# The end of the expert stage: fillers, fetched rows and three additions by GpSimd

### Which function is being tuned?

```python
g_w, g_idx = lax.top_k(g_prob, 1)                      # one of 4 groups
e_w, e_idx = lax.top_k(softmax(e_sel), 2)              # two of its 4 experts
combine = sum(one_hot(expert_id, 16) * (g_w * e_w))    # (tokens, 16)
h = silu(einsum('nd,edf->nef', xt, w_gate)) * einsum('nd,edf->nef', xt, w_up)
y = einsum('nef,efd->nd', h * combine, w_down)
x = x + gate * y
```

### Which lines change?

TensorE loses the two fillers ahead of the last down halves, in both layers. The products of tile 1's gathered rows for the left half move from before the right down halves to behind them. In layer 1 tile 2's gathered rows for the right half are also summed by TensorE (four more matmuls), with two diagonal weight matrices `rw2` that VectorE makes during the last pair. VectorE's order changes: in layer 0 tile 0's right half comes ahead of `rows_summed(2)`; in layer 1 tile 1's left half comes ahead of it, `rows_summed(2)` covers only the left 512 columns, and tile 0's right half follows it. In layer 1 the additions to x of the left halves (of the last pair's part, one for each tile) are made by GpSimd, each when VectorE has made its product. All three stores wait for all three of them. The semaphore `root_done` is moved out of the per-layer set; `placed` counts 21 steps in layer 1.

```diff
-PLACED = LAST_WEIGHTED + 14
+PLACED = (LAST_WEIGHTED + 14, LAST_WEIGHTED + 13)
+POOLED = (13, 14, 19)
...
@@ SyncE, behind the experts of layer 1
                 sp.wait_ge(S[1]["added"], count * T + at_tile)
+                sp.wait_ge(x_pooled, count * T)
...
@@ TensorE, down of the last pair
                     if i == PAIRS - 1:
-                        keep_busy(2, 512)
                         pe.wait_ge(s["down_half"], at_pass[0] * 32 + 32)
...
                             first_halves(it)
-                            fetched_rows(0, False, True).then_inc(s["last_mm"], 1)
                             for e in range(2):
                                 weights_in(i, 4 + e)
...
-                def fetched_rows(half, start, stop):
+                def fetched_rows(t, half, start, stop):
...
-                    if half == 0:
-                        pe.wait_ge(s["rows1"], at_pass[0] * ROWS_IN[1] + ROWS_IN[1])
+                    pe.wait_ge(s[f"rows{t}"], at_pass[0] * ROWS_IN[t] + ROWS_IN[t])
                     for j, rows in enumerate((m["own"], second_rows[n])):
-                        done = mm(bank[LAST_BANKS[1][half]][:, :], m["rw"][:, j, :], rows[:, 1, here],
-                                  start=(start and j == 0), stop=(stop and j == 1))
+                        done = mm(bank[LAST_BANKS[t][half]][:, :], m["rw"][:, j, :] if t == 1 else m["rw2"][:, j, :],
+                                  rows[:, t, here], start=(start and j == 0), stop=(stop and j == 1))
...
                 def after(p):
 
+                    fetched_rows(1, 0, False, True).then_inc(s["last_mm"], 1)
                     pe.wait_ge(s["oe_ready"], p * (2 * PAIRS) + 2 * PAIRS)
                     last_pair(0, 1, True, True).then_inc(s["last_mm"], 1)
-                    last_pair(2, 1, True, True).then_inc(s["last_mm"], 1)
-                    fetched_rows(1, True, False)
+                    if n == 0:
+                        last_pair(2, 1, True, True).then_inc(s["last_mm"], 1)
+                    else:
+                        last_pair(2, 1, True, False)
+                        fetched_rows(2, 1, False, True).then_inc(s["last_mm"], 1)
+                    fetched_rows(1, 1, True, False)
                     last_pair(1, 1, False, True).then_inc(s["last_mm"], 1)
...
@@ VectorE, last pair
+                        if last and n == 1 and e == 0:
+                            dve.wait_ge(s["last_mm"], at_pass[0] * LAST_MM + 1)
+                            for j in range(2):
+                                v.tensor_scalar(m["rw2"][:, j, :], ident, m["hw"][:, j, 2:3], None, ALU.mult)
...
-                    def rows_summed(t):
+                    def rows_summed(t, here=slice(0, D)):
...
-                        if t == 2:
+                        if t == 2 and (n, half) != (1, 1):
                             await_step(step(v.tensor_tensor(other, other, last_pair, ALU.add)))
                             last_pair = other
-                        await_step(step(v.tensor_tensor(other, last_pair, gates[:, SIDE[t], here], ALU.mult)))
+                        gated = step(v.tensor_tensor(other, last_pair, gates[:, SIDE[t], here], ALU.mult))
+                        if (n, half) == (1, 0):
+                            assert gated == POOLED[t]
+                            return
+                        await_step(gated)
                         added = v.tensor_tensor(x[:, t, here], x[:, t, here], other, ALU.add)
...
                     rows_summed(0)
                     gated_rows(0)
                     last_added(0, 0)
-                    rows_summed(2)
-                    last_added(1, 0)
                     if n == 0:
                         last_added(0, 1)
+                        rows_summed(2)
                         next_norm(0, p)
+                        last_added(1, 0)
                         last_added(1, 1)
                         last_added(2, 0)
                         last_added(2, 1)
                     else:
+                        last_added(1, 0)
+                        rows_summed(2, slice(0, 512))
+                        last_added(0, 1)
                         last_added(2, 0)
-                        last_added(0, 1)
                         last_added(2, 1)
                         last_added(1, 1)
...
@@ GpSimd, collect, behind the gathers
+                    if n == 1:
+                        for t in range(T):
+                            pool.wait_ge(s["placed"], p * PLACED[n] + POOLED[t])
+                            g.tensor_tensor(x[:, t, 0:512], x[:, t, 0:512], second_rows[n][:, t, 0:512], ALU.add)\
+                                .then_inc(x_pooled, 1)
```

More of the change, by code:

```diff
@@ L215, in trunk @@
             "h_ready", "hT_done", "hT_ready", "oe_ready", "oe_out", "rows0", "rows1", "rows2",
-            "placed", "down_half", "root_done", "added", "wc_ready", "last_mm",
+            "placed", "down_half", "added", "wc_ready", "last_mm",
         )} for n in range(2)]
@@ L235, in trunk @@
         y_out = sem("y_out")
-        norm_act, norm_dve = sem("norm_act"), sem("norm_dve")
+        norm_act, norm_dve, root_done, x_pooled = sem("norm_act"), sem("norm_dve"), sem("root_done"), sem("x_pooled")
         LATE = 16 * 11
@@ L324, in trunk @@
         second_rows = [ring[SLOT_ORDER[n][0]][:, 0:T * D].rearrange("p (t d) -> p t d", t=T) for n in range(2)]
+        MOE["rw2"] = MOE["gw"][:, :, :, :].rearrange("p t e s -> p (t e s)")[:, 0:2 * P].rearrange("p (j q) -> p j q", j=2)
         MOE["diag"] = MOE["own"][:, 0, :].rearrange("p (b n) -> p b n", b=2)
@@ L434, in expert_weights @@
                         sp.wait_ge(S[n]["added"], p * T + (T - 1))
+                        if n == 1:
+                            sp.wait_ge(x_pooled, p * T)
                 elif n == 0:
@@ L805, in body @@
                     if last:
-                        pe.wait_ge(s["placed"], at_pass[0] * PLACED + LAST_WEIGHTED)
+                        pe.wait_ge(s["placed"], at_pass[0] * PLACED[n] + LAST_WEIGHTED)
                         for t in range(T):
@@ L1616, in next_norm @@
                 dve.wait_ge(norm_act, done * 2 + (2 * t + 2 if t == 0 else 2 * t))
-                v.reciprocal(stat[:, 0, 8 + t:9 + t], stat[:, 2, t:t + 1]).then_inc(S[0]["root_done"], 1)
-                dve.wait_ge(S[0]["root_done"], done + (1 if t == 0 else t))
+                v.reciprocal(stat[:, 0, 8 + t:9 + t], stat[:, 2, t:t + 1]).then_inc(root_done, 1)
+                dve.wait_ge(root_done, done + (1 if t == 0 else t))
                 v.tensor_scalar(xn[:, t, :], x[:, t, :], stat[:, 0, 8 + t:9 + t], None, ALU.mult).then_inc(norm_dve, 1)
@@ L1726, in then @@
                         ins.then_inc(s["placed"], 1)
-                        dve.wait_ge(s["placed"], p * PLACED + turn[0])
+                        dve.wait_ge(s["placed"], p * PLACED[n] + turn[0])
                     flat = {k: m[k][:, :, :].rearrange("p j t -> p (j t)")
@@ L1812, in await_step @@
                     def await_step(count):
-                        dve.wait_ge(s["placed"], p * PLACED + count)
-                    def rows_summed(t):
-                        own_row, other = m["own"][:, t, :], second_rows[n][:, t, :]
+                        dve.wait_ge(s["placed"], p * PLACED[n] + count)
+                    def rows_summed(t, here=slice(0, D)):
+                        own_row, other = m["own"][:, t, here], second_rows[n][:, t, here]
                         dve.wait_ge((s["rows0"], s["rows1"], s["rows2"])[t], p * ROWS_IN[t] + ROWS_IN[t])
@@ L1839, in last_added @@
                             added.then_inc(s["added"], 1)
+                    if n == 1 and not isinstance(p, int):
+                        dve.wait_ge(x_pooled, p * T)
                     rows_summed(0)
```

### Where does the old version spend its time?

The page is one execution under the profiler, slowest core; times in us unless marked ns, Lnnn a source line. Parts: engine busy times, 40 slices in busy tenths (PEclk is TensorE's granted clock), DMA queues, the critical chain, the costliest instruction groups (busy, mean ns, idle before and its releaser), DMA issues.

```text
span 1188.5 us, 19790 instructions
## 1 busy us (share of the span) xinstructions
PE 1112.5 (94%) x8492; PEld 656.5 (55%) x8492; DVE 415.5 (35%) x1060; ACT 228.8 (19%) x530; POOL 124.5 (10%) x223
## 2 busy tenths in 40 slices
PE   4999999998999899999997899989989899999986
PEld 1666666665444566666553444434545656666552
DVE  2155656556712340000103555307743320000105
ACT  3211011101211411111111311116732411111110
POOL 0334433333000000000002000000000000000002
PEclk9999999999999999999999899999989999999999
DMA  9975444435941569999999933236750599999995
GB/s 347 300 261 152 133 143 143 143 143 214 362 172 68 180 274 422 425 427 426 427 425 338 387 106 112 89 143 228 267 230 15 185 381 429 425 426 423 425 416 203
DMA packets 101888, 321.27 MB, mean 270 GB/s; under 512 B 3984, under 2 KB 39104, under 8 KB 86432
## 3 DMA queue, kind: packets, MB, share of 16 engines
q1 hardware_dynamic: 93296, 298.05, 65.5%
q0 software_dynamic: 3248, 10.87, 2.7%
q10 hardware_dynamic: 5248, 10.98, 2.4%
HBM read 305.73 MB, written 14.16 MB: 269 GB/s over the span
## 4 chain that ended last, share of the span: by engine, by line
PE 75%; DMA 15%; DVE 4%; issue 2%; ACT 2%; POOL 0%; POOLq 0%; SPq 0%; ACTq 0%; DVEq 0%
PE bank L736 14%; PE bank L885 11%; PE bank L1081 11%; DMA ring<-in_moe_w_down 8%; PE bank L631 7%; PE bank L760 6%; PE bank L725 4%; PE bank L526 4%; PE bank L894 4%; PE bank L1012 3%; DMA ring<-in_moe_w_up 3%; DMA ring<-in_w_ada 2%; PE bank L910 2%; PE bank L617 1%; DMA ring<-expert_rows,moe_row 1%
## 5 line engine op out<-in xcount | busy, mean ns | idle before, releaser
L736 PE MATMUL bank<-ring,xn 128*64 128x256 f32 x1536 | 170.3, 380 | 4.7 <-DMA ring<-in_moe_w_up 4.2
L736 PEld LDWEIGHTS bank<-ring,xn 128*64 128x64 f32 x1536 | 110.1, 137 | 67.7 <-DMA ring<-in_moe_w_up 7.2
L885 PE MATMUL bank<-uT,ring 128*128 128x384 f32 x384 | 135.1, 496 | 0.0
L1081 PE MATMUL bank<-ring,uT 128*128 128x512 f32 x288 | 128.3, 599 | 2.5 <-issue 1.3
L1795 DVE TENSOR_TENSOR moe_hh<-xn,bank 128x256 f32<-128x256 f32 x32 | 13.5, 421 | 299.7 <-ACT xn L1274 299.6
L885 PEld LDWEIGHTS bank<-uT,ring 128*128 128x128 f32 x384 | 69.2, 190 | 42.6 <-issue 2.4
L1081 PEld LDWEIGHTS bank<-ring,uT 128*128 128x128 f32 x288 | 53.9, 192 | 66.9 <-issue 65.8
L760 PE MATMUL bank<-ring,xn 128*64 128x512 f32 x384 | 85.5, 596 | 0.5 <-DMA ring<-in_moe_w_down 0.3
L631 PE MATMUL bank<-ring,uT 128*128 128x512 f32 x192 | 83.9, 592 | 0.0
L725 PE MATMUL bank<-moe_g,moe_h 128*128 128x128 f32 x672 | 81.1, 277 | 0.8 <-DVE moe_g L1685 0.8
L725 PEld LDWEIGHTS bank<-moe_g,moe_h 128*128 128x128 f32 x672 | 77.3, 192 | 5.8 <-issue 5.8
(11 more groups left out here) (283 smaller groups left out, 1300.8 us busy)
## 6 DMA issues: line engine op xcount, KB each, us to landing
ring<-in_w_ada SPq DMA_DIRECT2D x24, 2048.0 KB, 9.1
ring<-in_moe_w_gate SPq DMA_DIRECT2D x24, 2048.0 KB, 18.3
ring<-in_moe_w_up SPq DMA_DIRECT2D x24, 2048.0 KB, 22.2
ring<-in_moe_w_down SPq DMA_DIRECT2D x20, 2048.0 KB, 24.5
ring<-in_hgrn_w_in SPq DMA_DIRECT2D x32, 512.0 KB, 8.8
moe_ring<-in_moe_w_gate SPq DMA_DIRECT2D x8, 2048.0 KB, 22.4
moe_ring<-in_moe_w_up SPq DMA_DIRECT2D x8, 2048.0 KB, 25.3
moe_ring<-in_moe_w_down SPq DMA_DIRECT2D x8, 2048.0 KB, 20.7
```

Source lines behind the costliest of these rows:

```text
L736: last = mm(bank[2 + e][64 * g:64 * g + 64, 256 * part:256 * part + 256], m["xe"][:, k, 64 * e:64 * e + 64], cols(slot)[:, k, 256 * g:256 ...
L885: last = mm(to[:, 0:TOK], w[:, k, f, :], uT[:, k, :], start=(k == 0), stop=(k == KC - 1))
L1081: last = mm(bank[b % 2][:, :], uT[:, k, t * P:(t + 1) * P], cols(slot)[:, k, :], start=(k == 0), stop=(k == KC - 1))
```

### How fast was the old version?

| | |
|---|---|
| median of 3 runs | 1190.73 us (1187.53 to 1193.35) |
| profiled execution | 1190.32 us, of it span 1188.5 us |
| mean granted TensorE clock | 0.988 of full |
| TensorE busy | 1112.5 us, 94% of the span |
| VectorE, ScalarE, GpSimd busy | 415.5, 228.8, 124.5 us |
| moved from and to HBM | 305.73 MB read, 14.16 MB written |
| chain that ended last | TensorE 75%, DMA 15%, VectorE 4%, issue 2%, ScalarE 2% |

### What happened to the run time?

Run time went down by 0.53%.

| kernel | median of runs, us | lowest to highest, us | ratio to before, 95% interval |
|---|---|---|---|
| before | 1189.86 (18 runs) | 1186.96 to 1195.70 | |
| after | 1183.95 (18 runs) | 1178.97 to 1189.45 | 0.9947, 0.9935 to 0.9959 |

By the ratio the change saves 0.53%, that is 6.3 us (4.9 to 7.7 by the interval; the medians alone differ by 5.9), where 5.2 us or 0.44% were forecast. The profiled execution of after took 1178.97 us, span 1177.1, and is the shortest of its 18 runs, so it must not be set against the one of before alone. To compare profiles, each layer's end is measured from the moment at which TensorE begins behind ScalarE's last copy of the hidden rows: with its fillers in before, with the first down halves in after.

A forecast was written before the change was run, and what follows sets the result against it. Layer 0's end was taken as bound by second down halves behind a gather, then TensorE's pause; layer 1's by VectorE, then stores. Savings of 3.7 + 1.5 = 5.2 us from 1190.3 gave 1185.1 us, range 1182.0 to 1188.8.

The forecast's parts named there:

- Step (a): Layer 0's down halves: without the fillers, everything behind them in TensorE's queue starts 1.91 us earlier.
- Rival (E): Without fillers the clock falls to 1.2 GHz at both layers' down halves; slower, some 1215 us; chance 0.05.
- Step (b): Layer 0: tile 1's products move behind the second down halves; with the fillers gone, TensorE ends 3.72 us earlier.
- Step (c): Layer 0: VectorE's new order gives tile 0's norm at 652.4, 2.3 us before TensorE wants it.
- the pause itself I leave at 3.25 us: TensorE's pause between layer 0's last product and the next layer's transposes keeps its length, so the start moves by 3.7 us.
- Rival (D): Layer 0's gain is lost in the pause: TensorE's restart hangs on something the profile doesn't name; 1188.8 us; chance 0.10.
- Rival (B): The clock doesn't fall at layer 0's end pause; up to 2.3 us more saved, 1182.8 us; chance 0.17.
- Steps (d) to (g): Layer 1's end: shorter VectorE list, GpSimd additions of 1.3 us holding VectorE, three bunched stores; end 1.5 us earlier.
- The hold: Layer 1: GpSimd's additions keep VectorE waiting, 0.87 us at tile 2's row sum and 0.7 at tile 2's last addition.
- rival (C): Layer 1: VectorE isn't held by GpSimd; 6.0 us saved in all, 1184.3 us; chance 0.08.

The follow-up runs named there:

- the fastest kernel: The changed kernel with VectorE making GpSimd's three additions and two fillers in the wait for the query weights; 1180.66 us, ratio 0.9919 to before.
- the shifted kernel: The kernel before with 128 short matmuls more, earlier in layer 0; the pause stayed, 3.41 us.
- the early kernel: The changed kernel with the first query block's load waiting for tile 1's gathered rows in place of tile 2's; tile 1's transposes at +30.08 us.
- r_after: The changed kernel profiled a second time, no edit; tile 1's transposes at +30.22 us, end of span at +26.85 us.
- the two with VectorE's additions: Two profiles of the changed kernel with GpSimd's three additions in layer 1 back on VectorE; timed 1182.86 us, ratio 0.9942 to before.
- the second pair: Both kernels, before and after, profiled once more with no edit; the two profiles differ by 5.6 us, 4.0 of it in layer 0.

### Why was the prediction right, point by point?

**Step (a), the fillers**: right. 1.91 us forecast, 1.92 measured in the kernel that has them again. **Rival (E)**, that they held up the clock at the down halves, did not come in either profile of after; the down halves take 3.65 us. Without fillers it came in the profile of the fastest kernel (5.35 us), but the shifted kernel has it with the fillers in place (2.90 us for 1.98, then 4.39 for 3.65), so their absence is not shown to be its cause. The clock also fell where the fillers alone were taken out, 10 us later, behind the wait for rows. That mechanism was not among the rivals; by it the removal without the reorder is slower than before. The loss that (E) gives for layer 0, 16 - 3.7, is 12.3 and not 12.5.

**Step (b), the reorder**: right, with the last product at +17.00 (forecast +17.25), second halves at +7.14 (+7.2).

**Step (c), the norm and the pause**: the norm was sized rightly, over at 649.61 or +18.0 (forecast +18.2). The term that failed is "the pause itself I leave at 3.25 us". It is 1.05 us, and the norm, to which I gave 2.3 us of cover, is what ends it. My reason, that "issue" means TensorE's own and so a fixed length, was wrong: it is the rest of TensorE's branch, 6.82 us long in before and 3.94 in after, and the length hangs on whether the weight stream is under way, as the two kernels with a moved stream show. The transposes came 2.4 us earlier than forecast (+18.05 against +20.5). **Rival (D)** had the right kind of cause, a restart that hangs on something other than TensorE's end, with the weight stream as its reason. Its effect was the wrong way round: in after TensorE reaches the branch ahead of the stream, and the restart comes earlier than in my sum. Where the stream comes first, as in the early kernel, the restart is held by it (+19.1).

**What took the place of the pause**: the first query block. Its issue waits for the rows of tile 2 and stands at +12.8 in after and +12.5 in before (+13.0 and +12.6 in the second profiles), a little later where the forecast had "none later"; it lands 8.6 to 9.3 us later, at +21.4 to +22.4. The forecast let the chain be "TensorE's up to the weight stream of layer 1" and gave this landing no price. It costs 2.28 to 3.4 us of wait, and the clock fell behind it in three of four such profiles (r_after and the two with VectorE's additions). It also fell in the early kernel, behind the 2.07 us of "issue" and a wait of 1.00. So the 3.7 us of layer 0 came out by luck: a pause 2.2 us too long in the sum, and a wait that was not in it. The two errors nearly cancel: tile 1's transposes are 4.0 us earlier in the second pair (34.26 to 30.22), and 3.9 to 4.5 over all profiles of after's order with a fallen clock (30.08 to 30.35, from 34.26 to 34.55), against 3.7 forecast. **Rival (B)**, the clock kept, was what the first profile of after had: 7.0 us in layer 0, where (B) has 6.0, since the pause was shorter as well.

**Steps (d) to (g), layer 1**: right in the mechanisms, but for VectorE's start: tile 2's row sum begins behind tile 1's multiply at +13.75 (+13.35 in the second profile) and waits for no landing, where the forecast had the landing at +14.18. VectorE's end at +22.05 (forecast 1182.2, which is +22.3), GpSimd's addition 1.26 us (1.3), the first store right behind its third one, the end 6.57 us after that first issue (6.75). The hold was mis-sized in both places and evens out: the two operations of the row sum took 2.28 us beside GpSimd (2.69 in the second profile) and 1.23 without, so 1.05 (1.46) lost, not 0.87; the addition lost 0.56, not 0.7. The prediction's own times, 1175.05 less 1174.08, give 0.97 for the first; and half of 0.79 and 1.32 is 0.40 and 0.66, not 0.45 and 0.72, though the latter lie nearer to the 0.48 and 0.75 measured. The tensor_scalar is held too, 0.64 and 1.05 us in the two profiles against 0.48, which no row of before could show; so **rival (C)** falls, and the trace agrees with the rule of the Trainium skill (SBUF — State Buffer, Who interferes with whom). The gain is 0.65 to 1.8 us for 1.5 forecast: it is after that is steady (26.82 and 26.85), and before that varies (27.5 and 28.6): VectorE waited 1.04 us for tile 2's rows in its first profile and not at all in the second.

**Sum.** 3.9 to 4.5 in layer 0 and 0.65 to 1.8 in layer 1 give 4.6 to 6.3 us; the timed runs give 6.3 (4.9 to 7.7). What is above 5.2 would fit runs in which the clock was kept, as in the profiled one; how often it is kept is not shown. (The mean granted clock was 0.991 in the profiled run and 0.990 in two others of the 18, 0.981 to 0.988 in the rest.)

**Open.** Why the granted clock sometimes falls at the first down halves already, with fillers ahead (the shifted kernel) and without (the fastest kernel's profile). Why TensorE's branch takes 3.3 us and more even without a weight stream, when the other engines' take 0.05 to 0.07. Whether a store that waits only for its own tile's addition by GpSimd would win back the 0.7 us that the bunched stores cost: it was not tried.

### What carries over to other kernels?

A pause marked "issue" is no constant: look for a branch of that engine that ends with the pause and for the data stream that was started ahead of it. Before taking fillers or a wait off TensorE, ask what it will wait for next and for how long, since every wait of 2.96 us or more in this stretch cost the wait and the clock behind it; the removal of the fillers paid only where TensorE had other work for that time. An addition handed to GpSimd costs VectorE, too, when both read SBUF, and every store that waits for the last of such additions leaves later: moving work off the bound engine lost 0.9 us here, in two profiles against two.

### What did the runs show of the hardware that was not expected?

- TensorE's branch over skipped code took 3.3 to 3.9 us (once 5.0) when it began ahead of the weight stream's issue, 6.2 to 7.0 us when it began behind it. A packet of the "instruction" queue came 1.7 to 2.1 us behind ScalarE's copy in the first case and 4.6 to 5.4 us in the second, where TensorE restarted 2.6 us after it.
- Behind waits of TensorE of 2.96, 3.10, 3.19, 3.27, 3.40 and 5.86 us the matmuls ran for a while at half speed (14 matmuls 7.97 to 8.71 us for 6.28, down halves 4.82 for 3.65; granted clock 0.50 in the first); behind the one of 2.28 us the clock stayed at 1.00. It fell behind two shorter pauses in a row, too: 2.07 and 1.00 us (14 matmuls 8.76), 1.89 and 1.31 us (9.28).
- VectorE beside GpSimd's addition, both reading SBUF: addition 1.25 us for 0.69, scalar_tensor_tensor 1.64 for 0.75, tensor_scalar 0.64 to 1.05 for 0.48 (all 128x512).
